# Smaller first loads with waits between them, a first slot split block by block, and products of zeros at the start

## The chip, the cores and the metric

The kernel runs on one core of one Trainium2 chip. The metric is the device time of one execution in microseconds; lower is better. Three timed executions of the kernel before took 881.93, 883.56 and 883.57 us; the median is 883.56 us.

## What is computed

The program is one layer of a hybrid decoder for 256 tokens of width 2048, in float32:

```
h = rmsnorm(x, attn_norm_g)
proj = h @ w_in                      # 2048 x 6152: FoX q|k|v, MoBA q|k|v, 8 forget logits
fo = rmsnorm(fox_attention(...), fox_out_norm_g)      # 8 heads of 128, forget-gate bias, causal
mo = rmsnorm(moba_attention(...), moba_out_norm_g)    # 8 heads of 128, relative-position bias, causal
x = x + concat(fo, mo) @ w_out
x = x + hier_moe(rmsnorm(x, ffn_norm_g), ...)         # 16 experts of width 512, two per token
return rmsnorm(x, final_norm_g)
```

Only the first product, `h @ w_in`, and what feeds it are touched by the change. The gain of the first norm is multiplied into x on the way in; the norm's own factor per token (`rs`) is applied to the product afterwards.

## The kernel before, in words

**Products.** A float32 product is made of three matmuls in float32r: high part by high part, high by low and low by high. For the tokens, `hT_hi` and `hT_lo` hold the parts of xT times gain (16 blocks `k` of 128 rows of the contraction, 256 tokens each). For the weights, ScalarE rounds half a slot of `ring` into `w_hi` (`high`, L508 to L518), and VectorE subtracts to make `w_lo` (`low`, L787 to L794). Both have room for four halves. TensorE then runs 12 matmuls of 512 columns for each half (`half_product`, L1201): two blocks k, two halves of the tokens, three matmuls each.

**Slots.** The weights come in slots of 1 MiB: four blocks k by 512 columns. `ring` holds 6 slots. Each of the four groups of heads has 12 slots (`SLOTS_QKV`): four each for q, k and v. Group 0 is written out in Python loops, groups 1 to 3 are in a hardware loop. So a slot is 24 matmuls on TensorE.

**Order of the loads.** All loads of this stage go through SyncE's one queue, in program order (L386 to L406): the first columns of `small` (gains, the table of relative positions `relT`, and `onehot`), the first quarter of xT (4 blocks), the first and the second half of slot 0, the second quarter of xT, slot 1, the third and fourth quarters of xT, slot 2, the rest of `small`, slots 3 and 4, x itself in two parts (L404), slot 5, and then each slot once the ring slot six before it has been split (`halves_split`). Nothing but the ring holds SyncE back.

**The engines at the start.** ScalarE goes through the 16 blocks of xT, rounding each into `hT_hi` (L526), and puts the four halves of slots 0 and 1 behind blocks 1, 3, 6 and 7 (L528). The halves of slot 2 and later follow the 16 blocks, in `period`. VectorE has the same order for `hT_lo` (L800) and `w_lo`. TensorE begins with one small product of relT and onehot (L1231); VectorE copies it (`band`, L797), and TensorE waits for that copy before slot 0.

**The end of the q slots.** Ahead of period 4 ScalarE squares x (L592, 3.8 us for two halves) behind slot 5's roundings, then takes a root; VectorE makes `rs`; ScalarE moves q out of the banks into `by_token` (L570); and only then it rounds slot 6. TensorE multiplies 16 narrow products for the forget logits behind slot 3 (L1218) and turns the heads behind slot 5 (L1279).

**GpSimd.** It waits for all of `small`, multiplies the small weights by their gains (L715), waits for VectorE's `band` copy, stores it to DRAM (L719), and reads it back as overlapping rows, 512 KiB, into `windows` (L723). The first attention needs this only in group 1.

## Time and profile before

| | us |
|---|---|
| median of the timed executions | 883.56 |
| the profiled execution | 882.62 |
| its span | 880.8 |
| TensorE busy in the span | 849.5 (96%) |
| VectorE busy | 362.2 (41%) |
| ScalarE busy | 278.6 (32%) |
| GpSimd busy | 45.7 (5%) |

The time holds the span and 1.8 us around it. The page divides the span into 40 slices of 22 us; DMA's share is 9 tenths in the first two of them, with 335 and 385 GB/s, and again in the last half, where the experts' weights are read at about 420 GB/s. Times in the trace's views count from the start of the span. In a timeline each line has the start, the duration, the engine, the line of the program, and what is written from what; the bracket at the end gives idle time ahead of the instruction and what ended it. A matmul's duration includes its filling and draining, so the distance between starts tells the pace.

### The profile page before, as it was taken

Reading aid. Unit: us, or ns where it says so; the run is one execution under the profiler, and the core shown is the slowest. Engines: PE = TensorE matmul, PEld = TensorE weight load, DVE = VectorE, ACT = ScalarE, POOL = GpSimd, SP = SyncE. Lnnn points to the kernel's source line nnn. Section 1 sums busy time; section 2 is a strip of 40 time slices with the busy share of each in tenths; the row PEclk is TensorE's granted clock in tenths of the full one; section 3 lists DMA queues with packets and bytes.
Section 4 is the critical chain, followed back from the end, with each engine's and each line's share of the span. In section 5 each row is a group of like instructions: output and inputs, shape, how many; then the busy total and the mean of one; then the engine's idle time right before and its main releaser. Section 6 shows DMA issues by size and latency. Waiting matters only on the chain.

```text
span 880.8 us, 11276 instructions
## 1 busy us (share of the span) xinstructions
PE 849.5 (96%) x4152; PEld 527.1 (60%) x4152; DVE 362.2 (41%) x609; ACT 278.6 (32%) x420; POOL 45.7 (5%) x46
## 2 busy tenths in 40 slices
PE   6999999999999999999999999999999999999993
PEld 4778888888888888886435344353543534434331
DVE  6364664566566466764202131221313223132126
ACT  6574454554555465452004111011110111101104
POOL 1101130012002001000000000000000000000002
PEclk9999999999999999999999999999999999999997
DMA  9985557457445587858799999999999999999993
GB/s 335 385 293 178 195 175 247 145 175 236 159 146 189 190 303 268 333 163 316 293 424 375 390 421 420 418 420 419 421 421 420 422 421 419 423 421 420 422 418 136
DMA packets 67792, 281.28 MB, mean 319 GB/s; under 512 B 4752, under 2 KB 4912, under 8 KB 45104
## 3 DMA queue, kind: packets, MB, share of 16 engines
q1 hardware_dynamic: 66544, 276.63, 80.9%
q0 software_dynamic: 1216, 4.24, 1.6%
q8 instruction: 19, 0.31, 0.1%
q14 instruction: 13, 0.11, 0.0%
HBM read 278.70 MB, written 2.14 MB: 319 GB/s over the span
## 4 chain that ended last, share of the span: by engine, by line
PE 82%; DMA 8%; SPq 5%; DVE 2%; ACT 1%; issue 1%; DVEq 0%; ACTq 0%
PE bank L1518 22%; PE bank L1197 12%; PE bank L1199 12%; PE bank L1198 12%; PE bank L1550 10%; PE bank L1482 6%; DMA extra<-in_w_up 3%; DMA ring<-in_w_down 3%; DMA ring<-in_w_in 2%; SPq L423 2%; PE bank L1447 2%; PE bank L1448 1%; PE bank L1247 1%; SPq L430 1%; PE bank L1256 1%
## 5 line engine op out<-in xcount | busy, mean ns | idle before, releaser
L792 DVE TENSOR_TENSOR w_lo<-ring,w_hi 128x1024 fp32r<-128x1024 f32 x128 | 163.9, 1286 | 117.9 <-ACT w_hi L518 117.5
L518 ACT ACTIVATE w_hi<-ring 128x1024 fp32r<-128x1024 f32 x128 | 133.5, 1057 | 117.3 <-PE bank L1199 105.9
L1197 PE MATMUL bank<-w_hi,hT_hi 128*128 128x512 f32 x384 | 153.2, 399 | 5.6 <-DVE w_lo L792 5.6
L1199 PE MATMUL bank<-w_hi,hT_lo 128*128 128x512 f32 x384 | 150.4, 392 | 0.0
L1198 PE MATMUL bank<-w_lo,hT_hi 128*128 128x512 f32 x384 | 150.1, 391 | 0.0
L1518 PE MATMUL bank<-ring,xeT 128*64 128x512 f32 x384 | 86.5, 597 | 0.7 <-DMA ring<-in_w_up 0.7
L1197 PEld LDWEIGHTS bank<-w_hi,hT_hi 128*128 128x128 f32 x384 | 72.6, 189 | 21.8 <-issue 6.8
L1199 PEld LDWEIGHTS bank<-w_hi,hT_lo 128*128 128x128 f32 x384 | 72.4, 188 | 15.5
L1198 PEld LDWEIGHTS bank<-w_lo,hT_hi 128*128 128x128 f32 x384 | 72.6, 189 | 14.5
L1108 DVE TENSOR_TENSOR y_sum<-y_sum,bank 128x512 f32<-128x512 f32 x56 | 36.6, 684 | 77.4 <-PE bank L1448 77.0
L1482 PEld LDWEIGHTS bank<-pickD,x 128*128 128x128 f32 x496 | 57.1, 192 | 18.7 <-issue 18.7
L1482 PE MATMUL bank<-pickD,x 128*128 128x128 f32 x496 | 61.5, 280 | 0.0
L1129 DVE TENSOR_TENSOR y_lo<-bank,y_hi 128x512 fp32r<-128x512 f32 x32 | 22.1, 692 | 92.3 <-ACT y_hi L667 92.2
L1518 PE MATMUL bank<-extra,xeT 128*64 128x512 f32 x256 | 58.2, 598 | 1.3 <-DMA extra<-in_w_up 1.3
L1518 PE MATMUL bank<-early_a,xeT 128*64 128x512 f32 x256 | 57.8, 597 | 1.0 <-DMA early_a<-in_w_up 0.8
L1092 DVE TENSOR_TENSOR xeT<-bank,small 128x512 f32<-128x512 f32 x31 | 21.4, 692 | 88.8 <-PE bank L1482 88.8
L1518 PEld LDWEIGHTS bank<-ring,xeT 128*64 128x64 f32 x384 | 26.4, 137 | 49.4 <-issue 48.4
L656 ACT ACT_TABLE_LOAD x8 | 10.3, 1283 | 141.8 <-PE bank L1518 141.8
L667 ACT ACTIVATE y_hi<-bank 128x512 fp32r<-128x512 f32 x32 | 19.1, 597 | 103.4 <-PE bank L1550 103.4
L1197 PE MATMUL bank<-w_hi,oT_hi 128*128 128x512 f32 x128 | 51.3, 400 | 0.3 <-DVE x L922 0.3
L1199 PE MATMUL bank<-w_hi,oT_lo 128*128 128x512 f32 x128 | 50.0, 391 | 0.0
L1198 PE MATMUL bank<-w_lo,oT_hi 128*128 128x512 f32 x128 | 49.9, 390 | 0.0
(199 smaller groups left out, 820.6 us busy)
## 6 DMA issues: line engine op xcount, KB each, us to landing
ring<-in_w_in SPq DMA_DIRECT2D x47, 1024.0 KB, 5.2
ring<-in_w_gate SPq DMA_DIRECT2D x26, 1024.0 KB, 18.3
ring<-in_w_up SPq DMA_DIRECT2D x22, 1024.0 KB, 22.6
extra<-in_w_up SPq DMA_DIRECT2D x20, 1024.0 KB, 17.7
ring<-in_w_out SPq DMA_DIRECT2D x16, 1024.0 KB, 5.1
early_a<-in_w_gate SPq DMA_DIRECT2D x16, 1024.0 KB, 17.4
early_a<-in_w_up SPq DMA_DIRECT2D x16, 1024.0 KB, 24.2
ring<-in_w_down SPq DMA_DIRECT2D x16, 1024.0 KB, 22.6
```

Of the source, the lines that this page charges most:

```text
L518: nc.scalar.activation(w_hi[:, n % SPLITS, :], ring[:, at, cols], ACT.Copy).then_inc(halves_hi, 1)
L667: nc.scalar.activation(y_hi[:, cb * 512:(cb + 1) * 512], bank[2 + cb][:, :], ACT.Copy).then_inc(y_moved_act, 1)
L792: ins = nc.vector.tensor_tensor(w_lo[:, n % SPLITS, :], ring[:, at, cols], w_hi[:, n % SPLITS, :].bitcast(F32), ALU.subtract)
L1092: nc.vector.tensor_tensor(xeT[:, 4 * c:4 * c + 4, :], bank[GATHER_BANKS[c]][:, :].rearrange("p (k s) -> p k s", k=4), gT[:, 2 * KD + 4 * c ...
L1108: nc.vector.tensor_tensor(part, part, bank[SCATTER_BANKS[n % 4]][:, :], ALU.add).then_inc(scat_moved, 1)
L1129: nc.vector.tensor_tensor(y_lo[:, cols], bank[2 + cb][:, :], y_hi[:, cols].bitcast(F32), ALU.subtract).then_inc(y_moved_dve, 1)
L1197: nc.tensor.matmul(dst, hi, rhs_of(rhs[0]), start=first, stop=False)
L1198: nc.tensor.matmul(dst, hi, rhs_of(rhs[1]), start=False, stop=False)
L1199: return nc.tensor.matmul(dst, lo, rhs_of(rhs[0]), start=False, stop=last)
L1482: last = nc.tensor.matmul(bank[GATHER_BANKS[c]][:, k * P:(k + 1) * P], x_rows(half, kd), pickD[:, half, :], start=(half == 0), stop=(half ...
L1518: last = nc.tensor.matmul(bank[m][e * CAP:(e + 1) * CAP, :], xeT[:, kd, e * CAP:(e + 1) * CAP], s[e][:, k * 512:(k + 1) * 512], start=(kd ...
L1550: last = nc.tensor.matmul(bank[2 + cb][e * CAP:(e + 1) * CAP, :], hidT[:, k, e * CAP:(e + 1) * CAP], s[e][:, cb * 512:(cb + 1) * 512], sta ...
```

## The change

The loads of the first stage are cut smaller and reordered: 48 columns of gains, two blocks of xT, the first two blocks of slot 0 one by one, two blocks of xT, the second half of slot 0, then alternately four blocks of xT and the halves of slots 1 and 2. SyncE waits for an earlier transfer to land ahead of most of these. xT comes in five parts, of which the last four blocks now stand behind slot 2. relT and onehot follow behind xT, and the rest of `small` behind slot 3; x stays between slots 4 and 5, behind a wait for slot 3. Slot 0 is rounded, subtracted and multiplied block by block. The halves of slot 1 follow blocks 5 and 7. The product of relT and onehot moves behind slot 1 on TensorE, its copy on VectorE to period 2. At its start TensorE multiplies zeros, three products of 512 columns (`sqs`, which GpSimd has cleared), into a bank that is not otherwise in use.

```diff
--- before.py
+++ after.py
@@ -57,6 +57,8 @@
 
 FREE = 1
 
+WARM_UPS = 3
+
 
 SCATTERS = 8
 Y_BLOCKS = D // 512
@@ -78,7 +80,8 @@
                   ("wr", KD * (NG + NE) + 12), ("bf", HALF * FOX), ("rb", HALF * (NG + NE)), ("add4", NG + NE)):
     COLS[_name] = slice(C_N, C_N + _n)
     C_N += _n
-FIRST_COLS = COLS["onehot"].stop
+GAIN_COLS, FIRST_COLS = COLS["gT"].stop, COLS["onehot"].stop
+XT_PARTS = ((0, 2), (2, 4), (4, 8), (8, 12), (12, 16))
 QUAD = 32
 
 
@@ -256,9 +259,12 @@
         bank = [ctx.enter_context(nc.psum_tensor(f"bank{i}", [P, 512], F32)) for i in range(8)]
 
 
-        xT_in_s = [sem(f"xT_loaded{c}") for c in range(4)]
+        xT_in_s = [sem(f"xT_loaded{c}") for c in range(len(XT_PARTS))]
+        gains_loaded = sem("gains_loaded")
+        first_block_in = [sem(f"first_block_in{k}") for k in range(2)]
+        first_half_in = {s: sem(f"first_half_in{s}") for s in (1, 2)}
+        blocks_hi, blocks_split = sem("blocks_hi"), sem("blocks_split")
         x_loaded, gfin_loaded = sem("x_loaded"), sem("gfin_loaded")
-        first_half_in = sem("first_half_in")
         parts_ready = sem("parts_ready")
         parts_moved = sem("parts_moved")
         first_part_full, first_part_moved = sem("first_part_full"), sem("first_part_moved")
@@ -383,26 +389,48 @@
                 sp.dma_start(ring[:, s % RING, :].rearrange("p (k n) -> p k n", k=KPS),
                              w_in_v[:, j, :, bass.ds(col, 512)]).then_inc(slot_in[s % RING], 16)
 
-            sp.dma_start(small[:, 0:FIRST_COLS], small_in[:, 0:FIRST_COLS]).then_inc(first_loaded, 16)
+            sp.dma_start(small[:, 0:GAIN_COLS], small_in[:, 0:GAIN_COLS]).then_inc(gains_loaded, 16)
             def xT_load(c):
-                sp.dma_start(xT[:, 4 * c:4 * c + 4, :], xT_in[:, 4 * c:4 * c + 4, :]).then_inc(xT_in_s[c], 16)
+                ks = slice(*XT_PARTS[c])
+                sp.dma_start(xT[:, ks, :], xT_in[:, ks, :]).then_inc(xT_in_s[c], 16)
 
             xT_load(0)
-            for part, landed in enumerate((first_half_in, slot_in[0])):
-                sp.dma_start(ring[:, 0, part * HALF_SLOT:(part + 1) * HALF_SLOT].rearrange("p (k n) -> p k n", k=2),
-                             w_in_v[:, 0, 2 * part:2 * part + 2, 0:512]).then_inc(landed, 16)
+            for k in range(2):
+                sp.dma_start(ring[:, 0, k * 512:(k + 1) * 512], w_in_v[:, 0, k, 0:512]).then_inc(first_block_in[k], 16)
             xT_load(1)
-            qkv_load(0, 1, True)
+            def half_load(s, part):
+                sp.dma_start(ring[:, s, part * HALF_SLOT:(part + 1) * HALF_SLOT].rearrange("p (k n) -> p k n", k=2),
+                             w_in_v[:, s, 2 * part:2 * part + 2, 0:512]).then_inc(
+                                 slot_in[s] if part else first_half_in[s], 16)
+
+            half_load(0, 1)
+            sp.wait_ge(first_block_in[1], 16)
             xT_load(2)
+            sp.wait_ge(xT_in_s[1], 16)
+            half_load(1, 0)
+            sp.wait_ge(slot_in[0], 16)
+            half_load(1, 1)
+            sp.wait_ge(xT_in_s[2], 16)
             xT_load(3)
-            qkv_load(0, 2, True)
+            sp.wait_ge(first_half_in[1], 16)
+            half_load(2, 0)
+            sp.wait_ge(slot_in[1], 16)
+            half_load(2, 1)
+            sp.wait_ge(xT_in_s[3], 16)
+            xT_load(4)
+            sp.wait_ge(first_half_in[2], 16)
+            sp.dma_start(small[:, GAIN_COLS:FIRST_COLS], small_in[:, GAIN_COLS:FIRST_COLS]).then_inc(first_loaded, 16)
+            qkv_load(0, 3, True)
+            sp.wait_ge(xT_in_s[4], 16)
             sp.dma_start(small[:, FIRST_COLS:], small_in[:, FIRST_COLS:]).then_inc(small_loaded, 16)
-            for s in range(3, SLOTS_QKV):
-                qkv_load(0, s, True)
-                if s == 4:
+            qkv_load(0, 4, True)
+            sp.wait_ge(slot_in[3], 16)
+            for s in range(5, SLOTS_QKV):
+                if s == 5:
                     for h in range(HALF):
                         sp.dma_start(x_blocks[:, 1 + h::2, :], x_in[0, h * P:(h + 1) * P, :].rearrange(
                             "p (c n) -> p c n", n=512)).then_inc(x_loaded, 16)
+                qkv_load(0, s, True)
             with sp.Fori(1, HEAD_GROUPS) as hg:
                 for s in range(SLOTS_QKV):
                     qkv_load(hg, s, False)
@@ -509,8 +537,8 @@
 
                 s, at, cols = half_block(n)
                 done = 2 * SLOTS_QKV * h + n
-                if isinstance(h, int) and done == 0:
-                    act.wait_ge(first_half_in, 16)
+                if isinstance(h, int) and done in (2, 4):
+                    act.wait_ge(first_half_in[s], 16)
                 else:
                     act.wait_ge(slot_in[at], 16 * (SLOTS_QKV // RING * h + s // RING + 1))
                 if not (isinstance(h, int) and done < SPLITS):
@@ -519,14 +547,27 @@
 
             act.wait_ge(lf_zero, 1)
             nc.scalar.activation(sd[:, :], lf[:, 0, FOX:FOX + 2], ACT.Copy)
-            act.wait_ge(first_loaded, 16)
+            def high_block(k):
+
+                if k < 2:
+                    act.wait_ge(first_block_in[k], 16)
+                else:
+                    act.wait_ge(slot_in[0], 16)
+                cols = slice(k % 2 * 512, (k % 2 + 1) * 512)
+                nc.scalar.activation(w_hi[:, k // 2, cols], ring[:, 0, k * 512:(k + 1) * 512],
+                                     ACT.Copy).then_inc(blocks_hi, 1)
+
+            act.wait_ge(gains_loaded, 16)
             for k in range(KD):
-                if k % 4 == 0:
-                    act.wait_ge(xT_in_s[k // 4], 16)
+                for c, (k0, _) in enumerate(XT_PARTS):
+                    if k == k0:
+                        act.wait_ge(xT_in_s[c], 16)
                 nc.scalar.activation(hT_hi[:, k, :], xT[:, k, :], ACT.Copy,
                                      scale=gT[:, k:k + 1]).then_inc(hT_hi_ready, 1)
-                if k in (1, 3, 6, 7):
-                    high(0, (1, 3, 6, 7).index(k))
+                if k < KPS:
+                    high_block(k)
+                if k in (5, 7):
+                    high(0, (5, 7).index(k) + 2)
 
             def attend(h, s):
 
@@ -708,7 +749,7 @@
         def _(pool):
             nc.gpsimd.memset(lf[:, :, FOX:], 0.0).then_inc(lf_zero, 1)
             nc.gpsimd.memset(sqs[:, :, :], 0.0).then_inc(sq_added, 1)
-            pool.wait_ge(first_loaded, 16)
+            pool.wait_ge(gains_loaded, 16)
             pool.wait_ge(small_loaded, 16)
             for w, n, gains in ((wf, FOX, gT[:, 0:KD]), (wr, NG + NE, gT[:, 2 * KD:3 * KD])):
                 by_block = w[:, 0:KD * n].rearrange("p (k n) -> p k n", k=KD)
@@ -788,20 +829,28 @@
 
                 s, at, cols = half_block(n)
                 done = 2 * SLOTS_QKV * h + n
-                dve.wait_ge(halves_hi, done + 1)
+                dve.wait_ge(halves_hi, done - 1)
                 ins = nc.vector.tensor_tensor(w_lo[:, n % SPLITS, :], ring[:, at, cols],
                                               w_hi[:, n % SPLITS, :].bitcast(F32), ALU.subtract)
                 ins.then_inc(halves_split, 1)
 
-            dve.wait_ge(small_pe, 1)
-            nc.vector.tensor_copy(band, bank[7][0:HEADS, 0:384]).then_inc(small_dve, 1)
+            def low_block(k):
+
+                dve.wait_ge(blocks_hi, k + 1)
+                part, cols = k // 2, slice(k % 2 * 512, (k % 2 + 1) * 512)
+                nc.vector.tensor_tensor(w_lo[:, part, cols], ring[:, 0, k * 512:(k + 1) * 512],
+                                        w_hi[:, part, cols].bitcast(F32),
+                                        ALU.subtract).then_inc((blocks_split, halves_split)[k % 2], 1)
+
             for k in range(KD):
                 dve.wait_ge(hT_hi_ready, k + 1)
                 nc.vector.scalar_tensor_tensor(out=hT_lo[:, k, :], in0=xT[:, k, :], scalar=gT[:, k:k + 1],
                                                in1=hT_hi[:, k, :].bitcast(F32), op0=ALU.mult,
                                                op1=ALU.subtract).then_inc(hT_ready, 1)
-                if k in (1, 3, 6, 7):
-                    low(0, (1, 3, 6, 7).index(k))
+                if k < KPS:
+                    low_block(k)
+                if k in (5, 7):
+                    low(0, (5, 7).index(k) + 2)
 
             def attend(h, s, part):
 
@@ -872,6 +921,9 @@
                     by_head(h, 1, kT, 1.0, k_moved)
 
             for s in range(SLOTS_QKV):
+                if s == 2:
+                    dve.wait_ge(small_pe, 1)
+                    nc.vector.tensor_copy(band, bank[7][0:HEADS, 0:384]).then_inc(small_dve, 1)
                 if s == 4:
                     dve.wait_ge(small_pe, 2)
                     nc.vector.tensor_copy(sc[:, 0:T], bank[6][:, 0:T]).then_inc(small_dve, 1)
@@ -1227,9 +1279,10 @@
                                            skip_group_check=not stop)
                 return ins
 
-            pe.wait_ge(first_loaded, 16)
-            nc.tensor.matmul(bank[7][0:HEADS, 0:384], of("relT", BUCKETS + 1), of("onehot", BUCKETS + 1), start=True,
-                             stop=True).then_inc(small_pe, 1)
+            pe.wait_ge(sq_added, 1)
+            for _ in range(WARM_UPS):
+                nc.tensor.matmul(bank[6][:, :], sqs[:, 0, 0:P], sqs[:, :, :].rearrange("p o t -> p (o t)"), start=True,
+                                 stop=True)
 
             def attend(h, s):
 
@@ -1288,6 +1341,9 @@
                         pe.wait_ge(o_moved, FREE + 4 * h)
                 for part in range(2):
                     if not attending and b == 0:
+                        if s == 0:
+                            first_slot(part)
+                            continue
                         pe.wait_ge(hT_ready, KPS * j + 2 * part + 2)
                     half_product(h, 2 * s + part, (hT_hi, hT_lo), 2 * b, KPS * j + 2 * part, 0, KD - 1)
                 if s in (5, 9):
@@ -1295,10 +1351,23 @@
                 if attending:
                     attend(h, s)
 
+            def first_slot(part):
+
+                for k in (2 * part, 2 * part + 1):
+                    pe.wait_ge(hT_ready, k + 1)
+                    pe.wait_ge((blocks_split, halves_split)[k % 2], part + 1)
+                    for half in range(HALF):
+                        last = split_product(bank[half][:, :], (hT_hi, hT_lo), (w_hi, w_lo), k,
+                                             slice(half * P, (half + 1) * P),
+                                             lambda w, k=k: w[:, part, k % 2 * 512:(k % 2 + 1) * 512], k == 0, False)
+                last.then_inc(halves_used, 1)
+
             for s in range(SLOTS_QKV):
-                if s == 0:
-                    pe.wait_ge(small_dve, 1)
                 period(0, s, False)
+                if s == 1:
+                    pe.wait_ge(first_loaded, 16)
+                    nc.tensor.matmul(bank[7][0:HEADS, 0:384], of("relT", BUCKETS + 1), of("onehot", BUCKETS + 1),
+                                     start=True, stop=True).then_inc(small_pe, 1)
                 if s == 3:
                     pe.wait_ge(small_loaded, 16)
                     pe.wait_ge(wsmall_ready, 1)
```

## Rows read from the trace of the kernel before

**Rows 1.** The page: the span, its chain by engine, loads of 1 MiB.

```profile
span 880.8 us, 11276 instructions
...
PE 82%; DMA 8%; SPq 5%; DVE 2%; ACT 1%; issue 1%; DVEq 0%; ACTq 0%
...
ring<-in_w_in SPq DMA_DIRECT2D x47, 1024.0 KB, 5.2
```

**Rows 2.** The chain of waits, 0 to 60 us: start, duration, what.

```profile
4.62 0.61 SPq L388
...
5.80 2.77 SPq L399
...
18.83 17.38 DMA ring<-in_w_in
...
38.24 3.79 ACT heads_rows L592 x4
...
46.94 1.24 DVE w_lo L792
```

**Rows 3.** Timeline of ScalarE, 0 to 45 us.

```profile
15.20 3.29 ACT L526 ACTIVATE hT_hi<-xT,small 128x256 fp32r<-128x256 f32 x8
18.40 2.00 ACT L518 ACTIVATE w_hi<-ring 128x1024 fp32r<-128x1024 f32 x2
...
36.23 2.01 ACT L518 ACTIVATE w_hi<-ring 128x1024 fp32r<-128x1024 f32 x2 [7.12 <-DMA ring<-in_w_in]
```

**Rows 4.** Timeline of TensorE, 0 to 60 us.

```profile
3.47 1.46 PE L1231 MATMUL bank<-small 33*16 33x384 f32 x2 [3.47 <-DMA small<-in_small]
10.01 0.77 PE L1197 MATMUL bank<-w_hi,hT_hi 128*128 128x512 f32 x1 [5.08 <-DVE w_lo L792]
...
12.28 0.63 PE L1199 MATMUL bank<-w_hi,hT_lo 128*128 128x512 f32 x1
12.71 0.48 PE L1197 MATMUL bank<-w_hi,hT_hi 128*128 128x512 f32 x1
...
33.33 1.94 PE L1218 MATMUL bank<-xT,small 128*32 128x256 f32 x32
...
46.71 1.03 PE L1279 MATMUL bank<-small,by_token 128*128 128x128 f32 x8
48.22 0.50 PE L1197 MATMUL bank<-w_hi,hT_hi 128*128 128x512 f32 x1 [0.47 <-DVE w_lo L792]
```

**Rows 5.** Stretches: busy of PE, PEld, DVE, ACT, POOL; clock, DMA share, GB/s.

```profile
0.00:8.30 8.30, 1.46 (x2) 0.12 (x2) 1.43 (x3) 3.15 (x5) 0.77 (x6) 1.00 0.75 229
0.00:15.40 15.40, 6.85 (x20) 4.50 (x21) 7.19 (x12) 8.91 (x15) 0.77 (x6) 1.00 0.88 309
0.00:17.40 17.40, 8.85 (x29) 6.15 (x30) 9.19 (x15) 10.91 (x20) 0.77 (x6) 1.00 0.90 319
0.00:33.10 33.10, 24.55 (x98) 19.08 (x98) 18.77 (x27) 18.03 (x28) 5.60 (x10) 1.00 0.97 353
0.00:36.20 36.20, 27.65 (x134) 20.89 (x135) 18.77 (x27) 18.03 (x28) 5.60 (x10) 1.00 0.98 354
36.20:44.30 8.10, 8.10 (x39) 6.72 (x38) 3.44 (x8) 7.28 (x8) 0.00 (x0) 1.00 1.05 388
```

**Rows 6.** DMA issues at 4.6, 5.8 and 28.3 us: KB, us to landing.

```profile
xT<-in_xT SPq DMA_DIRECT2D x1, 512.0 KB, 10.8
...
small<-in_small SPq DMA_DIRECT2D x1, 588.0 KB, 13.8
...
windows<-band_dram POOLq DMA_DIRECT2D x1, 512.0 KB, 8.1
```

**Rows 7.** Timeline of VectorE, 0 to 45 us.

```profile
19.82 2.35 DVE L792 TENSOR_TENSOR w_lo<-ring,w_hi 128x1024 fp32r<-128x1024 f32 x2
```

**Rows 8.** Timeline of GpSimd, 0 to 45 us.

```profile
19.72 3.40 POOL L715 TENSOR_TENSOR small<-small 128x128 f32<-128x128 f32 x2 [18.41 <-DMA small<-in_small]
...
28.30 0.80 POOL L723 DMA_DIRECT2D windows<-band_dram  x1 [4.54 <-DMA band_dram<-windows]
```

## The prediction

> **What bounds the kernel now.** I read the page first, then the chain of waits for the first 60 us, since the change touches nothing later. The page says that TensorE carries 82% of the chain that ends last and DMA 8% [rows 1]. The reader is to see that the DMA part sits early. In the chain of the first 60 us one wait of 17.4 us stands out: from the issue of the load of slot 5 at 18.83 to its landing at 36.2 [rows 2]. Behind it come ScalarE's two roundings of slot 5, the squares of x (3.8 us), the root, the move to by_token, the rounding of slot 6, VectorE's subtraction for slot 6, and only then TensorE at 48.22 [rows 2, 3, 4]. I call this the **x chain**: 48.22 - 36.2 = 12.0 us from slot 5's landing to slot 6's first matmul.
>
> The timeline of TensorE tells the same from the other side. It starts at 10.01, runs without a gap to 47.74 (46.71 + 1.03), and idles 0.47 us before slot 6 [rows 4]. So two routes end within 0.47 us of each other: TensorE's own work since its start, and the x chain. A change at the start can give at most the 0.47 us by which TensorE's route is shorter, plus whatever the x chain gives. After slot 6 TensorE sets the pace, and its progress frees the slots that later loads wait for. So I carry a shift of slot 6's start to the end one for one.
>
> DMA is the resource behind both routes: from 36.2 to 44.3 it moves 388 GB/s without pause, and it moved 354 on average over the first 36.2 us [rows 5]. What matters in this stage is which bytes come first.
>
> **How landings follow from bytes.** I lay each load's place in the queue on the curve of delivered bytes. The last quarter of xT is issued at 4.62 and lands 10.8 us later, at 15.4 [rows 2, 6]. Ahead of it and in it are 0.23 MB of small, 2.10 MB of xT, and slots 0 and 1 with 2.10 MB: 4.42 MB. Delivered by then: 309 GB/s x 15.4 us = 4.76 MB [rows 5]. A load lands when the curve stands 0.35 MB past its own last byte. The same holds for the rest of small, which lands at 5.80 + 13.8 = 19.6 [rows 2, 6].
>
> **Part 1, the new order and the split of slot 0.** Ahead of the first block of slot 0 now lie 0.025 MB of gains and 0.26 MB of xT. That block ends at 0.55 MB, with the lead at 0.90 MB. The curve has 229 GB/s x 8.3 = 1.90 MB at 8.3 us and starts near 2 us, so about 5.0 us. One block costs half of ScalarE's 1.0 us [rows 3] and half of VectorE's 1.2 us [rows 7]: TensorE can start at about 6.2 instead of 10.01, a head start of 3.8 us. The second half of slot 0 ends at 1.60 MB, +0.35 gives 1.95 MB, about 8.4 us. Its rounding and subtraction reach TensorE at about 9.7, where two blocks (12 matmuls of 0.229 us, from 90 of them between 12.71 and 33.33 [rows 4]) end at 9.0. Slot 1's halves cost gaps of about the same size. TensorE is through slot 1 near 18.6, against 12.71 + 42 x 0.229 = 22.3 before.
>
> **Part 2, what takes the head start back.** ScalarE rounds slot 2 only behind all 16 blocks of xT. The last part of xT now stands behind slots 0, 1 and 2, where before it stood ahead of slot 2. Its place is 0.025 + 2.10 + 3.15 = 5.27 MB, with the lead 5.62 MB. The curve has 319 x 17.4 = 5.55 MB at 17.4 [rows 5], so it lands at 17.5 even if the queue never runs dry, against 15.4. Then four blocks of hT at 3.29/8 = 0.41 us make 1.64, one rounding 1.0, one subtraction 1.2 [rows 3, 7]: slot 2 can start at about 21.3. Before it started at 22.3 to 22.4. So of 3.8 us of head start **1.1 us** is left at slot 2, and TensorE idles about 2 us there. The moved product of relT and onehot (two pieces, 1.46 us at the low clock [rows 4], behind slot 1) hides in this idle time. Without that cover it would cost about 0.7. The edit of ScalarE's and VectorE's orders (four half-size pieces for two) costs a few tenths that hide in the same wait.
>
> **Part 3, the clock.** Before, the first six matmuls are 0.43 us apart (10.01 to 12.28) and later ones 0.229; 512 columns in 0.43 us is the level of 1.2 GHz, and 5.08 us of idle time stood ahead of them [rows 4]. Six times 0.2 is 1.2 us. The three products of zeros are 512 columns wide; by the 1.46 us of 384 columns each takes at most 1.95, 5.8 in all, from about 1.3 to 7.2 at the latest. That could hold up the first block by 1 us, which costs nothing, as slot 2 is set by data. The saved 1.2 us lies ahead of the same wait and is worth nothing by itself. What it could cost: the 2 us of waiting ahead of slot 2 lies between the 0.47 us, after which the clock stayed up, and the 5.08 us, after which it was low. Bounds 0 and +1.2, I take 0, nearer to the short gap.
>
> **Part 4, few under way.** SyncE now waits ten times in this stretch. Queued behind each wait are all later loads. Each time two transfers of 0.52 MB are still under way when the third is issued. No row shows this pattern. From the rows: the median of 47 loads of 1.05 MB, most of them alone under way, lands in 5.2 us [rows 1], 2.7 of which is its bytes at 388 GB/s, so 2.5 us are fixed and 0.52 MB takes 3.85 us alone. Three under way carry 1.57 MB / 3.85 us = 408 GB/s, just above 388. Two would carry 272. The delay d of the last part of xT is therefore 0 at one end, and 10.5 us x (388/272 - 1) = 4.5 us at the other (from 7 to 17.5 us). I take d = 0.8, near the first, since the count is three but the margin is 5%. The Trainium skill ("DMA: Bandwidth & Descriptors", Anatomy of one DMA) puts a fixed 2.0 us and bytes over 436 GB/s on one transfer, which makes 3.2 us for 0.52 MB and 490 GB/s for three, so it would give d = 0. The single load's 5.2 us here is above its 4.4, so I stay with the rows.
>
> **Part 5, the x chain.** Slot 5 stands behind the same bytes as before: 11.32 MB, with the lead 11.67 MB, which the curve reaches at 33.1 (353 x 33.1 = 11.68) [rows 5]. It landed at 36.2, since POOL's load of windows (0.52 MB, issued 28.30, landed 36.4 [rows 6, 8]) took turns with it. That load is now later: the rest of small stands one slot further back, + 1.05/0.388 = 2.7 us, at 22.3; POOL's products then take 3.4, and 28.30 - 23.12 = 5.2 us later windows is issued, at about 31. Its bytes come some 3 us after, so behind slot 5. Then slot 5 lands at 33.1 + d and the x chain would let slot 6 start at 45.1 + d. The copy of band on VectorE, now ahead of slot 4's pieces, is ready before POOL asks for it.
>
> **Sum.** TensorE's route: slot 2 1.1 us earlier, and the 0.47 us idle before slot 6 gone, since the x chain (45.1 + d) is now before TensorE's end (46.6 + d): 48.22 - 1.6 + d. With d = 0.8 that is -0.8 us. The profiled execution took 882.62 us (its span 880.8), so 881.8. It lies 0.9 below the median of the timed runs (883.56) and 0.7 above the lowest; I put the forecast between both bases, at **882.2**.
>
> **Rivals.** A difference under 0.2%, 1.8 us, can't be told from none. (A) *DMA runs dry between few transfers.* For it: no row has this pattern and the margin is 5%. Against it: three transfers are long enough by the 5.2 us. With d = 4.5 the sum is 882.6 - 1.6 + 4.5 = **885.5**, slower. It turns to a loss at d = 1.6 and to a measurable one at 3.4. (B) *Windows still meets slot 5.* Then the x chain keeps 36.2 + 12.0 = 48.2 + d and nothing is gained: **882.6 to 884**. For it: a wait of POOL could end sooner. Against it: its products wait for a load that moved back. (C) *The slow start is made by many transfers under way.* The curve gives 229 GB/s x 8.3 in the first 8.3 us, 300 GB/s from 2 us on, and 388 later [rows 5]. If fewer transfers run at 388 from the start, all landings come 1.4 us sooner, d is -1.4 and the sum is 882.6 - 1.6 - 1.4 = **879.6**, faster. For it: slow start and many short issues coincide. Against it: the same slots would be slow for any first loads. (D) *TensorE's head start survives whole*, 3.8 + 1.2 = 5 us, **878**: it needs slot 2's operands at 17.5, before the last part of xT lands at all. I give it 3%.
>
> **How the numbers follow.** Forecast 0.50, A 0.18, B 0.12, C 0.17, D 0.03. Faster by 0.2%: C, D, and 0.05 of the forecast's low end, 0.25. Slower: A, 0.18. The rest, 0.57, is the same. The range takes in C's better part at the low end, and d up to 4 at the high end: 879.8 to 885.0.
>
> **What would show it.** First block's matmul near 6 us; six or fewer matmuls at 0.43; idle time of about 2 us ahead of slot 2, released by VectorE's subtraction behind ScalarE behind the last part of xT; that part landing at 17.5 to 18.5; GB/s of 7 to 17 us near 370; slot 5's landing at 33 to 34, windows' bytes after it; no idle time ahead of slot 6. Slot 2 starting before 20 or after 24, or slot 6 starting outside 46.6 to 49, would make the forecast wrong.

## The result, and the profile after

The changed kernel takes 888.38 us (median of nine, 885.01 to 889.34), the kernel before 883.56 us. The ratio is 1.005, with a 95% interval of 1.004 to 1.006: the change costs 4.8 us. The forecast was 882.2 us with a range up to 885.0, and chances of 0.57 for no measurable difference and 0.18 for slower. It missed.

The profiled execution took 888.44 us, 5.8 more than the profiled one of before. The page of the changed kernel:

```profile
span 886.6 us, 11299 instructions
...
PE 84%; DMA 12%; DVE 2%; ACT 1%; issue 1%; SPq 0%; DVEq 0%; ACTq 0%
```

The part of DMA on the chain is now 12%, against 8% [rows 1]. That share alone doesn't tell the cost of the waits: the pages of kernels 1 and 4 below, which have none, show 11%. Where the time went is seen in the chain of waits, 0 to 60 us (start, duration, what), which answers to [rows 2]:

```profile
2.13 3.76 DMA ring<-in_w_in
5.91 5.44 DMA xT<-in_xT
11.37 5.70 DMA xT<-in_xT
17.08 5.54 DMA xT<-in_xT
...
25.33 1.24 DVE w_lo L833
26.70 0.77 PE bank L1249
```

The reader is to see four transfers in a row, with nothing between them. Each is issued when an earlier one has landed, and each of the three of xT takes 5.4 to 5.7 us for 0.52 MB. SyncE's issues, 5% of the whole chain before [rows 1], are now 0%. The last part of xT lands at 22.6; the prediction had 17.5 for a queue that never runs dry, and 18.3 with its allowance of 0.8.

TensorE's timeline, which answers to [rows 4]; the bracket is idle time ahead:

```profile
1.39 4.58 PE L1284 MATMUL bank<-sqs 128*128 128x512 f32 x6 [1.39 <-POOL sqs L751]
6.60 0.47 PE L1249 MATMUL bank<-w_hi,hT_hi 128*128 128x512 f32 x1 [0.63 <-DVE w_lo L841]
...
15.48 0.76 PE L1249 MATMUL bank<-w_hi,hT_hi 128*128 128x512 f32 x1 [2.63 <-DVE w_lo L833]
...
17.75 0.63 PE L1251 MATMUL bank<-w_hi,hT_lo 128*128 128x512 f32 x1
...
23.86 0.82 PE L1369 MATMUL bank<-small 33*16 33x384 f32 x2 [1.20 <-DMA small<-in_small]
26.70 0.77 PE L1249 MATMUL bank<-w_hi,hT_hi 128*128 128x512 f32 x1 [2.03 <-DVE w_lo L833]
...
31.54 0.63 PE L1251 MATMUL bank<-w_hi,hT_lo 128*128 128x512 f32 x1
...
53.78 1.03 PE L1332 MATMUL bank<-small,by_token 128*128 128x128 f32 x8
54.57 0.47 PE L1249 MATMUL bank<-w_hi,hT_hi 128*128 128x512 f32 x1
```

The start moved as forecast: the first block at 6.60 (forecast 6.2, before 10.01). But three stretches of waiting follow. Slot 1 waits 2.63 us for its first half, and its first seven matmuls then run 0.43 us apart. Slot 2 waits 1.20 and 2.03 us around the product of relT, starts at 26.70 where it started at 22.36 before, and its first twelve matmuls are 0.43 us apart, the level of 1.2 GHz. The slow matmuls of slot 1 lie ahead of the wait for slot 2's data and so don't add to the time; those of slot 2 do. Slot 6 starts at 54.57, with no idle time ahead. The account closes: 4.34 us (slot 2) + 12 x 0.2 = 2.4 us (clock) - 0.47 us (the old gap ahead of slot 6) = 6.3, and 54.57 - 48.22 = 6.35 us. At the end of the profiled executions 5.8 us of it are left, and 4.8 us in the medians.

The stretches of the first 22.6 us, in the columns of [rows 5]:

```profile
2.00:7.00 5.00, 4.37 (x8) 1.60 (x7) 1.73 (x4) 2.58 (x6) 0.00 (x0) 1.00 0.92 285
7.00:17.00 10.00, 7.08 (x28) 5.21 (x27) 6.40 (x11) 5.77 (x10) 0.00 (x0) 0.91 0.91 278
0.00:22.60 22.60, 17.67 (x54) 11.53 (x54) 10.07 (x18) 11.02 (x20) 0.78 (x6) 0.92 0.80 248
```

From 2 to 7 us the loads move 285 GB/s (263 before), from 7 to 17 us 278, where the kernel before moved 403. In the 22.6 us until the last part of xT has landed, 248 x 22.6 = 5.60 MB came in. The prediction's threshold for this landing was 5.62 MB. So in this kernel the landing agrees with the prediction's bytes, and it is the rate that does not; kernel 1 will show that the lead of 0.35 MB is no fixed number. ScalarE's and GpSimd's timelines show the rest of the stage:

```profile
8.34 0.63 ACT L557 ACTIVATE w_hi<-ring 128x512 fp32r<-128x512 f32 x1 [0.76 <-DMA ring<-in_w_in]
...
22.65 1.71 ACT L565 ACTIVATE hT_hi<-xT,small 128x256 fp32r<-128x256 f32 x4 [3.85 <-DMA xT<-in_xT]
...
39.53 2.10 ACT L546 ACTIVATE w_hi<-ring 128x1024 fp32r<-128x1024 f32 x2 [3.34 <-DMA ring<-in_w_in]
```

```profile
36.76 0.80 POOL L764 DMA_DIRECT2D windows<-band_dram  x1 [5.13 <-DMA band_dram<-windows]
```

Slot 5 lands at 39.5 (forecast 33.9), so the x chain would allow slot 6 at 51.5. TensorE's route is 3 us later than that. GpSimd's load of windows is now issued 2.8 us ahead of slot 5's landing, where it was 7.9 us before (28.30 and 36.2). It takes 7.3 us from issue to landing, so its bytes come behind slot 5, as forecast.

### The profile page after: what moved, and what is told of

Its sections match the earlier page's. It is cut to its first block, busy times and chain, and to the rows that moved or that the text cites. A ratio compares the mean times of both kernels' runs of the same rounds, so it can differ in the third digit from the quotient of the medians.

```text
span 886.6 us, 11299 instructions
## 1 busy us (share of the span) xinstructions
PE 856.6 (97%) x4158; PEld 530.2 (60%) x4158; DVE 363.1 (41%) x611; ACT 279.6 (32%) x422; POOL 43.7 (5%) x46
## 4 chain that ended last, share of the span: by engine, by line
PE 84%; DMA 12%; DVE 2%; ACT 1%; issue 1%; SPq 0%; DVEq 0%; ACTq 0%
PE bank L1587 21%; PE bank L1249 13%; PE bank L1251 13%; PE bank L1250 13%; PE bank L1619 11%; PE bank L1551 6%; DMA ring<-in_w_down 3%; DMA early_a<-in_w_down 3%; DMA extra<-in_w_up 3%; DMA xT<-in_xT 2%; PE bank L1516 2%; PE bank L1517 1%; PE bank L1300 1%; PE bank L1332 1%; PE bank L1309 1%
## 5 line engine op out<-in xcount | busy, mean ns | idle before, releaser
L833 DVE TENSOR_TENSOR w_lo<-ring,w_hi 128x1024 fp32r<-128x1024 f32 x126 | 161.7, 1289 | 117.3 <-ACT w_hi L546 116.9
L546 ACT ACTIVATE w_hi<-ring 128x1024 fp32r<-128x1024 f32 x126 | 131.7, 1057 | 116.0 <-PE bank L1251 111.5
```

What stands on the lines that cost most here:

```text
L546: nc.scalar.activation(w_hi[:, n % SPLITS, :], ring[:, at, cols], ACT.Copy).then_inc(halves_hi, 1)
L833: ins = nc.vector.tensor_tensor(w_lo[:, n % SPLITS, :], ring[:, at, cols], w_hi[:, n % SPLITS, :].bitcast(F32), ALU.subtract)
```

## The experiments

Each verdict is a ratio to the kernel before, run on the same chip, with its 95% interval. No kernel differs from it by more than 0.8% by its ratio; "faster" and "slower" below mean that the interval leaves out 1. The median of the kernel before was 883.24 us beside kernels 1 to 4, 883.04 beside 5 to 8, and 883.17 beside 9 to 12.

**1. Without the waits.** All ten `sp.wait_ge` between the second half of slot 0 and x are taken out; order and sizes stay.

```diff
             half_load(0, 1)
-            sp.wait_ge(first_block_in[1], 16)
             xT_load(2)
-            sp.wait_ge(xT_in_s[1], 16)
             half_load(1, 0)
...
```

> The changed kernel without SyncE's ten waits in the first stage; order and sizes of the loads stay. Theory (the waits leave DMA without work, then the clock falls): the last part of xT lands near 17.5 us instead of 22.6, slot 2 starts near 21.3 instead of 26.7, at most a few matmuls at 0.43 us, and the time is about 882 us. Rival (many transfers under way make each of the first landings late, and the order itself costs): the last part of xT still lands after 20 us and the time stays above 886.

884.09 us, 1.001 (0.9999 to 1.0021). TensorE's timeline, two stretches of DMA, and ScalarE's waits for the second half of slot 0, for the last part of xT and for slot 5:

```profile
15.02 0.47 PE L1239 MATMUL bank<-w_hi,hT_hi 128*128 128x512 f32 x1 [0.78 <-DVE w_lo L823]
...
23.24 0.47 PE L1239 MATMUL bank<-w_hi,hT_hi 128*128 128x512 f32 x1 [1.75 <-DVE w_lo L823]
...
48.48 0.47 PE L1239 MATMUL bank<-w_hi,hT_hi 128*128 128x512 f32 x1
```

```profile
2.00:7.00 5.00, 4.00 (x8) 1.50 (x7) 1.68 (x4) 2.56 (x6) 0.00 (x0) 1.00 0.85 242
7.00:17.00 10.00, 7.57 (x33) 5.66 (x32) 6.81 (x12) 7.26 (x14) 0.00 (x0) 1.00 1.03 390
```

```profile
9.78 0.63 ACT L547 ACTIVATE w_hi<-ring 128x512 fp32r<-128x512 f32 x1 [2.06 <-DMA ring<-in_w_in]
...
19.18 1.71 ACT L555 ACTIVATE hT_hi<-xT,small 128x256 fp32r<-128x256 f32 x4 [2.22 <-DMA xT<-in_xT]
...
34.82 2.01 ACT L536 ACTIVATE w_hi<-ring 128x1024 fp32r<-128x1024 f32 x2 [4.72 <-DMA ring<-in_w_in]
```

By the medians the waits cost 4.3 us, by the two ratios to the kernel before 3.5. Without them the rate is 390 GB/s, the last part of xT lands at 19.2, and in the profiled execution all matmuls of slots 1 and 2 are 0.23 us apart. The landing is later than the theory's 17.5: 312 GB/s x 19.18 = 5.98 MB had come in, so its lead was 0.71 MB and not 0.35. The rival, that the order alone would keep the loss, is refuted. The theory's time, 882 us, is that of the profiled execution (882.41) and not the median. The mean granted clock of each execution tells the ten apart: the five at 0.994 or 0.995 have a median of 882.4 us, the five at 0.990 to 0.993 one of 884.5. So in about half of the executions the clock also fell somewhere, which the profiled one doesn't show, and by the median nothing is gained even without the waits.

**2. Zeros in the gaps.** The waits stay; three more products of zeros stand behind slot 0, and two ahead of and two behind the product of relT.

```diff
                 period(0, s, False)
+                if s == 0:
+                    zeros(3)
                 if s == 1:
+                    zeros(2)
                     pe.wait_ge(first_loaded, 16)
...
+                    zeros(2)
```

> The changed kernel, with its waits, and more products of zeros on TensorE: three behind slot 0, two ahead of and two behind the product of relT, to fill the two idle stretches in which data is missing. Theory (2.4 us of the loss are twelve matmuls of slot 2 at the low clock): slot 2 starts at the same 26.7 us, all its matmuls are 0.23 us apart, and the time is about 886 us. Rival (the clock's share is nothing, all is data): the same 888.4.

887.12 us, 1.0047 (1.003 to 1.0063). TensorE at the start of slot 2 and of slot 6:

```profile
25.92 0.80 PE L1249 MATMUL bank<-w_hi,hT_hi 128*128 128x512 f32 x1
...
51.70 0.50 PE L1249 MATMUL bank<-w_hi,hT_hi 128*128 128x512 f32 x1
```

In the profile no run of matmuls of slots 1 and 2 is at 0.43 us, and slot 6 starts at 51.70, 2.9 us earlier than in the changed kernel. But the last part of xT also landed 1.3 us earlier in that execution (21.3), and the interval overlaps that of the changed kernel. So the pair was run again side by side, as 11 and 12.

**3. One more under way.** Each wait is for the transfer ahead of the one it was for.

```diff
             half_load(0, 1)
-            sp.wait_ge(first_block_in[1], 16)
             xT_load(2)
-            sp.wait_ge(xT_in_s[1], 16)
+            sp.wait_ge(first_block_in[1], 16)
             half_load(1, 0)
...
```

> Each wait of SyncE is for the transfer ahead of the one it was for, so four transfers of 0.5 MB are under way instead of three. Theory (a transfer's latency of 5.6 us at three under way is mostly fixed): the rate from 7 to 17 us rises from 285 towards 375 GB/s, the last part of xT lands near 19 us, the time is about 884. Rival (latency grows with what is under way, since DMA's engines are the limit): each transfer takes about 7.4 us, the last part of xT still lands at 22 us or later, 888.

884.79 us, 1.0013 (1.0001 to 1.0026). DMA in this kernel:

```profile
7.00:17.00 10.00, 7.60 (x33) 5.68 (x33) 6.85 (x12) 7.25 (x14) 0.00 (x0) 1.00 1.00 350
```

The rate is 350 GB/s, and the last part of xT lands at 19.4. The bytes under way over the rate, (1.57 + 0.52) MB / 350 GB/s, make 6.0 us for each transfer, worked out and not read, where the three of the changed kernel make 1.57 / 278 = 5.6. So a third more under way made each transfer only some 7% longer, near the theory, and the rival (7.4 us, 888) is refuted. One more transfer under way gives back 3.6 of the 4.3 us by the medians.

**4. The last part of xT ahead of slot 2.** No waits, and the order of before for this part.

```diff
             xT_load(3)
+            xT_load(4)
             half_load(2, 0)
             half_load(2, 1)
-            xT_load(4)
```

> No waits on SyncE, and the last part of xT is issued ahead of slot 2, as in the kernel before; the rest as in the changed kernel (small first parts, slot 0 block by block, zeros at the start). Theory (what took back the head start is the place of the last part of xT): slot 2 starts near 20 us, TensorE is through slot 5 by 46 us, and the x chain or TensorE's route lets slot 6 start at 45.5 to 46.5; the time is 880.5 to 881.5, faster than both. Rival (the x chain keeps slot 6 at 48): 882.5 to 883.5.

882.25 us, 0.9992 (0.9982 to 1.0003).

```profile
20.98 0.50 PE L1239 MATMUL bank<-w_hi,hT_hi 128*128 128x512 f32 x1
...
45.48 1.03 PE L1322 MATMUL bank<-small,by_token 128*128 128x128 f32 x8
46.99 0.50 PE L1239 MATMUL bank<-w_hi,hT_hi 128*128 128x512 f32 x1 [0.48 <-DVE w_lo L823]
```

Slot 2 starts at 20.98, without a gap behind relT's product. TensorE is through its work at 46.5, and slot 6 starts at 46.99, 0.48 us later: the x chain, from slot 5's landing at 35.0, is the later route again. The place of the last part of xT is shown to matter, as in the theory: slot 2 starts 2.3 us earlier than in kernel 1, and the time is 1.8 us lower, with intervals that just overlap. But the gain is smaller than forecast. Slot 2 was to start near 20 and slot 6 by 46.5 at the latest, and the time is above the theory's 880.5 to 881.5 and not clear of no difference to the kernel before.

**5. Two under way.** Each wait is for a later transfer.

```diff
             half_load(0, 1)
-            sp.wait_ge(first_block_in[1], 16)
+            sp.wait_ge(xT_in_s[1], 16)
             xT_load(2)
-            sp.wait_ge(xT_in_s[1], 16)
+            sp.wait_ge(slot_in[0], 16)
             half_load(1, 0)
...
```

> Each wait of SyncE in the first stage is for a later transfer than in the changed kernel, so that two transfers of 0.5 MB are under way behind the first six, not three. With three a transfer took 5.6 us and the rate from 7 to 17 us was 278 GB/s; with four it took about 6 us and the rate was 350. Theory (some 4.5 us of a transfer's time are there however few are under way, so the rate goes with their number): each still takes 4.8 to 5.2 us, the rate is 205 to 215 GB/s, the last part of xT lands near 28 us, and the time is about 894. Rival (a transfer alone takes the 3.85 us that the prediction worked out): 272 GB/s, the last part of xT lands at 23 us, the time stays near 889.

890.01 us, 1.008 (1.0062 to 1.0098), from two executions only. DMA; SyncE's issue of the third part of xT; and ScalarE when that part has landed:

```profile
7.00:17.00 10.00, 6.87 (x28) 5.09 (x27) 5.61 (x11) 5.89 (x10) 0.00 (x0) 0.95 0.74 229
```

```profile
7.01 0.34 SPq L395 DMA_DIRECT2D xT<-in_xT  x1
```

```profile
11.92 0.91 ACT L565 ACTIVATE hT_hi<-xT,small 128x256 fp32r<-128x256 f32 x2 [2.07 <-DMA xT<-in_xT]
...
25.14 1.71 ACT L565 ACTIVATE hT_hi<-xT,small 128x256 fp32r<-128x256 f32 x4 [5.64 <-DMA xT<-in_xT]
```

11.92 - 7.01 = 4.9 us; the others take 3.9 to 4.9. The rate is 229 GB/s and the last part of xT lands at 25.1, between the theory (28) and the rival (23). By bytes over rate a transfer takes 1.05 MB / 229 GB/s = 4.6 us here, with the moving of its own bytes in it: the share that is there whatever the number is less than the theory's 4.5 us, and the whole is more than the rival's 3.85. The time, 890, is nearer to the rival's 889 than to the theory's 894.

**6. Kernel 4, with x squared ahead of slot 5's roundings.**

```diff
             for s in range(SLOTS_QKV):
-                if s == 4:
+                if s == 3:
                     act.wait_ge(x_loaded, 16 * HALF)
...
+                if s == 4:
                     root(1)
```

> The kernel without waits and with the last part of xT ahead of slot 2, and ScalarE squares x ahead of slot 5's roundings instead of behind them. There slot 5's landing at 35.0 and the 12.0 us of the x chain let slot 6 start at 46.99, 0.48 us behind the end of TensorE's work. Theory (the x chain is the later route): slot 6 starts at 46.5 without idle time ahead of it, and the time falls by 0.5 us, to about 881.8, 0.998 of the kernel before. Rival (the squares now delay the roundings of slot 5 and the chain is no shorter): slot 6 at 47 or later, the time as without this edit.

881.95 us, 0.9986 (0.9978 to 0.9995).

```profile
11.87 0.47 PE L1240 MATMUL bank<-w_hi,hT_hi 128*128 128x512 f32 x1 [2.19 <-DVE w_lo L832]
...
13.57 0.63 PE L1240 MATMUL bank<-w_hi,hT_hi 128*128 128x512 f32 x1
...
47.88 0.47 PE L1240 MATMUL bank<-w_hi,hT_hi 128*128 128x512 f32 x1
```

The idle time ahead of slot 6 is gone. Slot 6 itself is not earlier in this profile: the second half of slot 0 landed late, TensorE waited 2.19 us for it, and from the sixth matmul behind that gap on seven ran 0.43 us apart, in spite of the zeros at the start. By its median the edit is worth nothing that kernel 4 doesn't show.

**7. The kernel before, with zeros and early squares.** Its loads are untouched; the edit of 6, and:

```diff
+            pe.wait_ge(sq_added, 1)
+            zeros(1)
             pe.wait_ge(first_loaded, 16)
             nc.tensor.matmul(bank[7][0:HEADS, 0:384], ...
+            zeros(4)
```

> The kernel before with its loads as they are; TensorE multiplies zeros around the product of relT (one ahead, four behind), and ScalarE squares x ahead of slot 5's roundings. Nothing else of the change. Theory (the head start's only lasting part on TensorE's route is the clock, 1.2 us, and it shows once the x chain is out of the way): the first matmuls of slot 0 are 0.23 us apart, slot 2 starts at 21.2, slot 6 at 46.6, and the time falls by 1.6 us, to 0.998 of the kernel before. Rival (the x chain cannot be moved this way): slot 6 still at 48, the time as before.

881.22 us, 0.9984 (0.9975 to 0.9993).

```profile
5.18 5.33 PE L1233 MATMUL bank<-sqs 128*128 128x512 f32 x8
10.04 0.69 PE L1198 MATMUL bank<-w_hi,hT_hi 128*128 128x512 f32 x1
...
46.78 0.47 PE L1198 MATMUL bank<-w_hi,hT_hi 128*128 128x512 f32 x1
```

No matmul of slot 0 is slow, and slot 6 starts at 46.78 with nothing idle ahead (forecast 46.6). This needs none of the new loads.

**8. Kernel 4 without zeros.**

```diff
-WARM_UPS = 3
+WARM_UPS = 0
```

> The kernel without waits and with the last part of xT ahead of slot 2, and no zeros at the start. Theory (the saved 1.2 us of slow matmuls lie ahead of waits for data and are worth nothing): the first matmuls of slot 0 are 0.43 us apart, the waits of 0.9 and 0.8 us ahead of blocks 2 and slot 1 shrink, slot 2 starts within 0.3 us of 21.0, and the time is the same as with the zeros. Rival: slot 2 and the end come 1.2 us later.

880.94 us, 0.9976 (0.9966 to 0.9986).

```profile
6.49 0.77 PE L1239 MATMUL bank<-w_hi,hT_hi 128*128 128x512 f32 x1 [6.49 <-DVE w_lo L831]
...
21.69 0.50 PE L1239 MATMUL bank<-w_hi,hT_hi 128*128 128x512 f32 x1
...
48.46 0.50 PE L1239 MATMUL bank<-w_hi,hT_hi 128*128 128x512 f32 x1 [1.07 <-DVE w_lo L823]
```

The first seven matmuls are slow, as six were before the change. Slot 2 starts at 21.69, 0.7 us later than with zeros and outside the 0.3 us of the theory, but the time isn't higher. Its median is 1.3 us lower, measured beside another set of runs of the kernel before, and the intervals just overlap. So the zeros at the start don't pay where waits for data follow them. Why the time should even be lower isn't shown. The granted clock points one way: it is 0.992 in five of the 22 executions of kernels 4 and 6, with zeros, and at least 0.993 in all 16 of kernels 8 and 9, without.

**9. Kernel 8 with early squares**, the two edits of 6 and 8 on kernel 4:

```diff
-WARM_UPS = 3
+WARM_UPS = 0
...
-                if s == 4:
+                if s == 3:
                     act.wait_ge(x_loaded, 16 * HALF)
```

> Small first parts and slot 0 block by block, no waits, the last part of xT ahead of slot 2, no zeros, and x squared ahead of slot 5's roundings. Without the last edit slot 6 started at 48.46 in its profile, 1.07 us behind TensorE's work, as slot 5 landed at 36.5. Theory (the x chain was the later route there): slot 6 starts at 47.1 to 47.4 without idle time ahead of it, and the time is 0.5 to 1 us lower, 880 to 880.5, or 0.997 of the kernel before, the lowest of all. Rival (TensorE's route is as late in most executions): 881, 0.998.

880.84 us, 0.9969 (0.9958 to 0.998), the lowest ratio of all, and faster than the kernel before and the changed one.

```profile
46.67 0.47 PE L1240 MATMUL bank<-w_hi,hT_hi 128*128 128x512 f32 x1
```

Slot 6 starts at 46.67, with nothing idle ahead, in the profiled execution, which was the slowest of the seven (882.64 us). The ratio is the theory's and the median the rival's, and the interval overlaps that of kernel 8: what the early squares add is not settled.

**10. The kernel before with early squares alone.**

```diff
-                if s == 4:
+                if s == 3:
                     act.wait_ge(x_loaded, 16 * HALF)
```

> The kernel before with one edit: x is squared ahead of slot 5's roundings. With this edit and zeros around the product of relT the time was 0.9984 of the kernel before, and slot 6 started at 46.78 instead of 48.22. Theory (of those 1.4 us the clock's part is 1.0 and the x chain's 0.47): here slot 6 starts at 47.7 and the time is 0.5 us below the kernel before, 0.9995. Rival (the x chain is the whole gain): 0.9984 as with the zeros.

883.19 us, 0.9994 (0.9985 to 1.0003).

```profile
10.56 0.76 PE L1198 MATMUL bank<-w_hi,hT_hi 128*128 128x512 f32 x1 [5.70 <-DVE w_lo L793]
...
48.25 0.47 PE L1198 MATMUL bank<-w_hi,hT_hi 128*128 128x512 f32 x1
```

No difference, as the theory had it. The idle time ahead of slot 6 is gone, but slot 6 starts at 48.25 and not at the theory's 47.7, since in this execution TensorE started 0.55 us later than before (10.56 against 10.01). Kernel 7, with the zeros, had 0.9984 against 0.9994 here. That points to the zeros for most of its gain, though the intervals overlap.

**11 and 12. The changed kernel again, and with more zeros in its gaps** (three ahead of the product of relT, not two). Kernel 11 has no edit; 12 has, on kernel 2:

```diff
-                    zeros(2)
+                    zeros(3)
                     pe.wait_ge(first_loaded, 16)
```

> The changed kernel itself, unaltered, beside the others of this job. Its earlier runs lay between 885.0 and 889.3 us, and the kernels with its waits differ from each other by less than that, so it is wanted on the same chip. Expected by every theory: 1.004 to 1.006 of the kernel before, and two stretches at the low clock, ahead of slots 1 and 2.

> The changed kernel with its waits and with products of zeros in both stretches of missing data: three behind slot 0, three ahead of and two behind the product of relT. Theory (of the loss, the twelve slow matmuls of slot 2 are 2.4 us): the time is 1.5 to 2.5 us below that of the unaltered changed kernel in the same job, 1.002 to 1.0035 of the kernel before. Rival (zeros cost as much as they save, or the low clock falls on this stretch in few executions only): within 0.7 us of the unaltered one.

888.24 us, 1.0057 (1.0044 to 1.007), and 887.07 us, 1.0044 (1.003 to 1.0059). TensorE in 11 and in 12:

```profile
26.69 0.77 PE L1249 MATMUL bank<-w_hi,hT_hi 128*128 128x512 f32 x1 [1.32 <-DVE w_lo L833]
...
28.97 0.63 PE L1251 MATMUL bank<-w_hi,hT_lo 128*128 128x512 f32 x1
...
53.49 0.47 PE L1249 MATMUL bank<-w_hi,hT_hi 128*128 128x512 f32 x1
```

```profile
25.57 0.79 PE L1249 MATMUL bank<-w_hi,hT_hi 128*128 128x512 f32 x1
...
51.29 0.50 PE L1249 MATMUL bank<-w_hi,hT_hi 128*128 128x512 f32 x1
```

In 11 slot 2 begins with seven slow matmuls, not twelve, in 12 with none. Slot 6 starts 2.2 us earlier in 12. About half of that is data again: the last part of xT landed at 21.3 in 12 and at 22.6 in 11, and slot 2 started 1.1 us earlier. The medians differ by 1.2 us. That is between the theory (1.5 to 2.5) and the rival (under 0.7), and the intervals overlap. That zeros keep the clock up is shown, in the profiles and beyond them: the mean granted clock is 0.988 to 0.992 in all 14 executions of the changed kernel and 0.993 to 0.995 in all twelve of kernels 2 and 12. How much of the loss in the time is the clock's is not settled.

## Why the prediction was wrong

**The bound before.** Two routes 0.47 us apart: held. With the x chain shortened alone (kernel 10) the time is the same, and slot 6 has no idle time ahead. A shift of slot 6 carried to the end one for one: held within the scatter of what follows. The span less the start of slot 6 is 832.6 us before, 832.0 after, 832.1 to 832.5 in kernels 1, 3, 4, 5, 6, 7 and 8, and 832.9 in kernel 11. In the profiles of kernels 2, 9, 10 and 12 it is 833.3 to 834.2. So a single execution can hide or add 1.5 us behind slot 6, and verdicts here rest on the medians.

**Part 1** held for the first block: head start 10.01 - 6.60 = 3.4 us against 3.8. Its end failed: "TensorE is through slot 1 near 18.6". The product of relT, which stands right behind slot 1, starts at 20.7 in kernel 1 and at 20.2 in kernel 4, without any wait of SyncE. I had gaps of about 0.7 us; ahead of the second half of slot 0 and of slot 1 they were 1.65 and 0.78 us in kernel 1, 0.88 and 0.81 in kernel 4. So even in kernel 4 only some 2 us of the head start are left by the end of slot 1.

**Part 2** held in kind. The place of the last part of xT takes the head start back: without waits (kernel 1) slot 2 starts at 23.2, and with this part moved forward (kernel 4) at 21.0. It was wrong in size: the landing came 1.7 us later than forecast even without waits, at 19.2 and not 17.5. I had slot 2 at 21.3 for a queue that never runs dry, with a lead of 0.35 MB taken from two landings of the old order. In kernel 1 the lead was 0.71 MB and the rate of the first 7 us lower.

**Part 3** failed. "Bounds 0 and +1.2, I take 0, nearer to the short gap." The waits grew with the late data: 2.63 us ahead of slot 1 and 1.20 + 2.03 us ahead of slot 2, and the clock fell in both. I had taken the upper bound from the six slow matmuls of the kernel before; here they were twelve, 2.4 us by the profile, and seven in the profile of kernel 11. Seven more in slot 1 cost nothing, as they lie ahead of a wait.

**Part 4 is the step that failed most.** "Three under way carry 1.57 MB / 3.85 us = 408 GB/s, just above 388." I took the time of a lone transfer and divided the bytes of three by it. Measured with two, three, four and unlimited transfers under way: 229, 278, 350 and 390 GB/s from 7 to 17 us, which by the bytes under way is 4.6, 5.6 and 6.0 us for one transfer of 0.5 MB at two, three and four. A transfer's time grows with its neighbours well below the full rate, so the lone one's time is no base for a margin of 5%. The Trainium skill's fit ("DMA: Bandwidth & Descriptors", Anatomy of one DMA) of 2.0 us and bytes over 436 GB/s, made for one transfer that GpSimd issues, would give an estimate of 490 GB/s for three; 278 were measured here on SyncE's queue, and the measurement decides. The landing was late by 22.6 - 17.5 = 5.1 us in all. Of these, 1.7 are there without the waits (part 2), and 3.5 us come with them: the d of this part, taken as 0.8 and inside its bounds of 0 and 4.5.

**Part 5.** The load of windows did land behind slot 5. That slot 5 then lands by bytes and the lead of 0.35 MB alone is refuted: in kernel 1 it landed at 34.8 with 347 x 34.8 = 12.08 MB delivered, a lead of 0.76. Whether windows had delayed it in the kernel before wasn't tried.

**The choice between the cases.** Rival (A) is what happened, DMA running dry between few transfers; its mechanism and its place were right. Its turning point of d = 1.6 fits kernel 1, where the last part of xT is 1.7 us late and slot 6 starts 0.26 us later than before. Its price, 885.5, left out the clock: with 5.1 us of late landing and 2.4 us of slow matmuls the same sum is 882.6 - 1.6 + 5.1 + 2.4 = 888.5, against 888.44 profiled. Both terms are read from that same profile, so this shows that no term is missing there, not what each is worth in the median. At slot 6 the forecast was 48.22 - 1.6 + 0.8 = 47.4 and 54.57 was measured: of these 7.2 us, 1.7 are the landing's place and lead (part 2), 2.7 the waits beyond the 0.8 (part 4) and 2.4 the clock (part 3). The range ended at d = 4 without the clock; the two costs can come together, since a stretch without data is also a stretch in which TensorE idles. (B) and (D) fell. (C) fell in size but not wholly in kind: from 2 to 7 us the loads moved 285 GB/s with the waits and 242 without them in kernel 1, far from 388 but more, and the second half of slot 0 reached ScalarE at 8.34 us against 9.78. The waits gave 1.4 us there and took 3.5 us at the last part of xT.

## What to carry to other kernels

A wait on the issuing engine that keeps few transfers under way has to be judged by the rate with that many under way, not by a lone transfer's latency. Here three of 0.5 MB gave 278 GB/s, where the same loads without waits moved 390. Ask of a head start which operand is last ahead of the next stage: here two thirds of it went to one load that had been moved back. And price missing data together with the clock that it can take down. The granted clock of all executions tells more of that than one profile.

## What the runs showed that was not expected

Few under way makes the second half of slot 0 land earlier, though the waits begin only behind its issue. It reached ScalarE between 8.1 and 8.7 us in the five profiles with two or three under way (the changed kernel and kernels 2, 5, 11 and 12), and between 8.9 and 10.4 in the six others with the new loads (kernels 1, 3, 4, 6, 8 and 9). The first part of xT shows no such difference: 4.3 to 4.8 and 4.4 to 4.7. The clock was low right behind a gap of 2.63 us ahead of slot 1 in the changed kernel. It fell within the first three matmuls behind gaps of 2.92 (kernel 5) and 2.70 us (kernel 11), and with the sixth behind the 2.19 us of kernel 6. It was low again behind the pairs of 1.20 and 2.03 and of 1.50 and 1.32 us around the product of relT. It stayed up over single gaps of 1.99 us in kernel 3 and 1.75 in kernel 1. The traces show no more than that. The Trainium skill ("TensorE: Matmul & The Clock Gate", HAM oscillation — how this bites in real kernels) tells of a kernel whose clock falls in each wait for data, so that the work behind it starts slow each time; the two slow stretches of the changed kernel agree, and the two gaps over which the clock stayed up don't. Slot 5 landed between 34.8 and 36.5 us in kernels 1, 4 and 8 with the same bytes ahead of it, a spread of 1.7 us that I can't explain.
